# Hybrid decoder block on eight cores: the loads from the first u unit on wait for the end of z0

**Trace summary.** The page is one execution under the profiler, slowest core; times in us unless marked ns, Lnnn a source line. Parts: engine busy times, 40 slices in busy tenths (PEclk is TensorE's granted clock), DMA queues, the critical chain, the costliest instruction groups (busy, mean ns, idle before and its releaser), DMA issues.

```text
span 373.8 us, 11238 instructions; the slowest of 8 cores (361.1 to 373.8 us)
## 1 busy us (share of the span) xinstructions
PE 331.3 (89%) x5098; PEld 278.9 (75%) x5098; DVE 184.4 (49%) x368; ACT 122.8 (33%) x214; POOL 25.6 (7%) x44
## 2 busy tenths in 40 slices
PE   4999799998899999999997999969676796879991
PEld 4876688876788998899886877769676775658870
DVE  1774948374124962487247878852010562222433
ACT  3831718448522672267325455200000100000003
POOL 1031000222000100010001000000000010000000
PEclk9899989999999999999999999996898999977887
DMA  7999999899951029952999967795999999998001
GB/s 173 312 319 339 332 331 331 302 331 327 331 208 64 5 92 286 328 201 71 309 317 342 313 229 220 259 300 208 293 335 330 308 315 323 336 345 293 4 3 28
DMA packets 15983, 94.30 MB, mean 252 GB/s; under 512 B 2048, under 2 KB 2304, under 8 KB 5568
## 3 DMA queue, kind: packets, MB, share of 16 engines
q1 hardware_dynamic: 15568, 92.92, 75.6%
q10 hardware_dynamic: 368, 0.68, 0.6%
HBM read 93.32 MB, written 0.26 MB: 250 GB/s over the span
## 4 chain that ended last, share of the span: by engine, by line
PE 82%; issue 10%; ACT 2%; DVE 2%; DMA 1%; ACTq 0%; SPq 0%; POOLq 0%; POOL 0%; DVEq 0%
PE narrow L1031 34%; PE wide L1008 9%; PE wide L1010 9%; PE wide L1009 9%; PE wide L1321 5%; PE aux L1140 2%; DMA seg<-x_cols 1%; PE aux L1155 1%; PE aux L1120 1%; PE wide L986 1%; PE wide L987 1%; PE wide L988 1%; PE aux L1094 1%; PE wide L1216 1%; PE aux L1129 1%
## 5 line engine op out<-in xcount | busy, mean ns | idle before, releaser
L1031 PEld LDWEIGHTS narrow<-late,raw 128*64 128x64 f32 x1920 | 70.1, 156 | 21.4 <-issue 20.1
L1031 PE MATMUL narrow<-late,raw 128*64 128x66 f32 x1920 | 71.3, 242 | 16.2 <-issue 15.4
L610 DVE TENSOR_TENSOR wlo<-raw,whi 128x512 fp32r<-128x512 f32 x56 | 39.1, 704 | 60.4 <-ACT whi L422 60.3
L1008 PE MATMUL wide<-t,whi 128*128 128x512 f32 x144 | 59.4, 412 | 2.5 <-DVE t L628 2.5
L422 ACT ACTIVATE whi<-raw 128x512 fp32r<-128x512 f32 x56 | 34.6, 628 | 70.6 <-PE wide L1010 48.3
L1010 PE MATMUL wide<-t,wlo 128*128 128x512 f32 x144 | 57.0, 396 | 0.0
L1009 PE MATMUL wide<-t,whi 128*128 128x512 f32 x144 | 56.7, 394 | 0.0
L1031 PEld LDWEIGHTS narrow<-nwin,raw 128*64 128x64 f32 x1408 | 43.3, 139 | 8.2 <-issue 8.1
L1031 PE MATMUL narrow<-nwin,raw 128*64 128x66 f32 (+1 forms) x1408 | 45.5, 225 | 3.9 <-issue 3.9
L669 DVE SCALAR_TENSOR_TENSOR xs<-wide,par,xs 128x511 f32<-128x511 f32 (+2 forms) x60 | 40.1, 744 | 0.0
L1008 PEld LDWEIGHTS wide<-t,whi 128*128 128x128 f32 x144 | 27.5, 191 | 9.1 <-issue 3.7
(11 more groups left out here) (196 smaller groups left out, 371.2 us busy)
## 6 DMA issues: line engine op xcount, KB each, us to landing
raw<-units SPq DMA_DIRECT2D x81, 1024.0 KB, 14.0
raw<-units SPq DMA_DIRECT2D x8, 256.0 KB, 8.0
raw<-units SPq DMA_DIRECT2D x4, 512.0 KB, 13.1
seg<-x_cols SPq DMA_DIRECT2D x4, 256.0 KB, 7.2
xw<-x_cols SPq DMA_DIRECT2D x3, 256.0 KB, 8.2
v_bias<-biases SPq DMA_DIRECT2D x1, 512.0 KB, 32.9
xs<-spatial ACTq DMA_DIRECT2D x1, 264.0 KB, 3.9
xs<-spatial_b ACTq DMA_DIRECT2D x1, 264.0 KB, 4.8
```

The costliest lines, as they stand in the source:

```text
L610: V.tensor_tensor(low_unit(u)[:, part], loaded_unit(u)[:, part], high(q).bitcast(F32), ALU.subtract).then_inc(lo_ready, 1)
L1008: MM(wide[:, f, :], high(q)[:, cut], th(k, 0, S), start=first, stop=False)
L1031: ins = MM(o[t * 64:(t + 1) * 64, f * n:(f + 1) * n], weights(u, kk, f * P + t * 64, f * P + (t + 1) * 64), rows(kk), start=first and kk = ...
```

**Starting point.**

- time, median of 2 runs: 378.0 us (377.74 to 378.26)
- the profiled execution's own time: 375.88 us
- its span, core 1, the slowest (all cores): 373.8 us (361.1 to 373.8)
- mean granted TensorE clock, core 1 (core 5, the fastest): 0.942 (0.979)
- busy: PE, PEld, DVE, ACT, POOL: 89%, 75%, 49%, 33%, 7%
- chain that ended last: PE 82%, issue 10%, ACT 2%, DVE 2%, DMA 1%
- DMA: 94.30 MB, mean 252 GB/s
- GB/s from 0 to 50 us, by 10 us, core 1: 187, 305, 327, 338, 336

**Reference program.**

```python
def reference(x, ...):                      # x (1, 512, 1024), float32, one layer
    n = rms_norm(h, norm1_w[l])
    proj = n @ w_in[l]                      # z, xBC, dt, u, v and the two gates
    z, xbc, dt_raw, uv, gates = jnp.split(proj, [...], axis=-1)
    y_a = ssd_branch(z, xbc, dt_raw, ...)   # causal conv, silu, chunked scan, * silu(z), rms_norm
    y_b = sgu_branch(uv + uv_b[l], ...)     # u * (W_s v + b), lower-triangular W_s
    g_a, g_b = jnp.split(jax.nn.sigmoid(gates + b_gate[l]), 2, axis=-1)
    p_a = y_a @ w_branch[l, :SSD_D_INNER]
    p_b = y_b @ w_branch[l, SSD_D_INNER:]
    h = h + (g_a * p_a + g_b * p_b) @ w_out[l]
    n = rms_norm(h, norm2_w[l])
    up = causal_dwconv(n @ w_up[l], conv_f_w[l], conv_f_b[l])
    a_up, v_up = jnp.split(up, 2, axis=-1)
    h = h + (jax.nn.silu(a_up) * v_up) @ w_down[l]
    return rms_norm(h, final_norm_w)
```

**Change tried.** The load of u00, and with it all that are issued behind it on the same queue, waits until TensorE has finished z01, the second half of z0. Up to then the queue holds `chan`, the two B and two C units, x, `w_dt` and the small inputs, the two z0 units and X00 and X01. The waits of unit 15 and those behind it stay as they are.

```diff
@@ -320,6 +321,8 @@
             for u in range(NU):
                 if u >= LOADS:
                     sp_eng.wait_ge(units_done, HELD.get(u - LOADS, u - LOADS) + 1)
+                elif u == U["u00"]:
+                    sp_eng.wait_ge(units_done, U["z01"] + 1)
                 if u < 2:
                     for i, part in enumerate(QUARTERS):
                         k = 4 * u + i
```

**Predicted.** TensorE bounds the kernel where the change acts. Removing stall and slow work saves 4.1 us on core 1, 1.7 on core 0; taking 3.2 gives 374.8 us, between 372.2 and 378.0, within 2% at 0.92.

**Effect.** Run time went up by 1.3%.

The changed kernel takes 380.35 us (median of 11 runs) beside 376.42 us for the kernel before (10 runs); the ratio is 1.0127, with a 95% interval of 1.0072 to 1.0182. The forecast was 374.8 us, counted from 378.0 us, the median of the two runs then known; 378.0 us was also the upper end of its range. Ratios here leave out runs in which the cores of one die were held back; a median does not, and the profiled execution of the kernel before was mildly held back.

What follows compares the result with a forecast made beforehand.

Steps and rivals of the forecast that it cites:

- The stall in z01: Inside z01 TensorE stands once, 2.67 us on core 1 and 1.71 on core 0, instructions late behind full queues; removed.
- the slow stretch behind it: After the stall on core 1, clock 0.81: the change takes away 0.64 us of slow matmuls and 0.46 of slow transposes.
- The idle time of DMA: From about 38 us until z01 is over near 45.5, DMA idles some 8 us; 2.6 MB made up later.
- its way to a slower end: Delayed loads run into narrow products after 118 us, stalls with clock falls, z0 stall stays: 2 to 3 us, 380.5 us.
- the price of the delayed loads: u units wanted near 77 us, first lands near 50; 8 us of transfer made up in 110 to 120.

**Why the prediction was wrong.**

**The cause.** The change made the kernel slower because it puts off X10, the first weight unit of the second X group, which ScalarE wants long before TensorE does. ScalarE makes the high part of a quarter of X10 between two copies of cb products (small products of TensorE inside X01, whose results lie in two PSUM banks, aux). With the hold X10 landed at 68 to 77 us, ScalarE stood 9 to 12 us for it, the copy behind it freed its aux bank late, and TensorE stood 2.6 to 6.0 us inside X01, a mean of 4.6 us where it had been 0.1. With only the X10 unit loaded ahead of the hold that wait is gone and the ratio is 0.9975 (0.9937 to 1.0014), beside 1.0139 (1.0078 to 1.0199) for the change in the same rounds. With the loads late and only the splitting of X10 moved to a later place in ScalarE's and VectorE's programs, the wait was gone too, though the kernel was no faster for it (377.5 us), since TensorE then stood 3.3 to 3.4 us for ScalarE's exponentials on every core. These two runs settle both links: the late unit, and the order in which ScalarE takes its work.

**The stall in z01: right, in its cause too.** The prediction said that TensorE's stall inside z01, the second unit of z0, and the slow stretch behind it would go, and read the stall as instructions that arrive late behind full queues. They went on all eight cores. From the first C record to X00, core 1 took 8.2 us instead of 12.2 (forecast gain 4.1, measured 4.0) and core 0 took 8.2 instead of 10.2 (forecast 1.7, measured 2.0). In the mean the first matmul of X0 (X00) starts 2.3 us early. The late arrival stands in the traces, in one transfer of 16 KB on a queue marked as instructions. Before, it began 5.3 to 6.2 us after the first C record, with the change 2.3 to 3.2 us after it. Over all eight profiled executions with their eight cores, TensorE stood at this record on 26 cores (0.2 to 2.7 us), and on each of them it went on 0.8 to 1.6 us after that transfer had ended; on the 38 others the transfer had ended 1.3 us or more before the record's turn.

**The idle time of DMA: right.** The queues were let idle for some 8 us in the mean (5 to 12 by core), about as much as forecast, the transfers put off were made up from 110 to 120 us (DMA share 0.99 instead of 0.31 on core 1, 2.4 MB more), and the narrow products behind stayed in a nearly quiet stretch (0.08). Stalls of narrow products there, which the prediction named as its way to a slower end, did not come, but for one of 0.7 us on core 2.

**The step that failed: when the delayed units are wanted.** The prediction set the price of the delayed loads at nothing by looking at the first use by TensorE: "The u units are wanted only after X0, near 77 us, and the first lands near 50.". That holds for u00, the first unit behind the hold, but it asked after the first held unit and the wrong engine. ScalarE and VectorE work ahead of TensorE on the wide units, so the first held unit that an engine waits for is the seventh, X10, and its user is ScalarE. What the runs showed in place of a price of nothing is TensorE's wait of 4.6 us in the mean for ScalarE's copy. The numbers for it were at hand: six units ahead of it and itself are 7.3 MB, which at 330 GB/s take 22 us, so from a release near 46 us it lands near 68 to 70. The need was at hand too. ScalarE already waited 2 to 7 us for X10 on seven of the eight cores before the change. TensorE did not feel it, since the copy was still in time, but on core 7 the reserve had run out (0.5 us of wait), and on core 4 the copy ended at 69.24 us for a product that began at 70.98. A gain of 2.3 us at z0 brings TensorE's need for that copy forward by as much, so part of the gain could not have been kept even with X10 no later than before. With the hold ended some 4 us earlier, when TensorE had done C1, X10 landed at 67 to 70 us and TensorE still waited 1.3 us in the mean.

**The sum.** Forecast -3.2 us. Measured in the mean of the cores: -2.3 us up to X00, +6.4 us from there to the end of X01 (4.5 of wait, 1.9 at the lower clock), +4.1 us together, and +5.0 us at the last down product; the median rose by 3.9 us. The measured 380.35 us lies beside the 380.5 us that the prediction gave for its slower end. That is chance: its way there was stalls of the narrow products behind 118 us and a z0 stall that stays; of the first one of 0.7 us came on one core, and the second went. The wait that did cost the time, TensorE's for ScalarE, stood in no term of the sum and not in this way either.

**What stays open.** When TensorE's instructions are asked for stands in no trace, so that full data queues hold their transfer back is inferred: it begins about 3 us later where the DMA share is near 1.0 than where it falls. The profile does not name the engine of that queue either; the link to TensorE is the order in time on the 64 cores. The part of the 5.0 us that arises behind X01 (0.9 us) was not traced.

**What to carry to other kernels.**

Before a load is put off, list every engine that reads the unit and the place in each engine's own program where it does so. Here the first reader of the wide weights is the engine that converts them, and what stands behind that read in its program waits as well. A wait that an off-path engine already has for a unit (here 2 to 7 us of ScalarE for X10) says that this load has no reserve, whatever TensorE's first use says. In a held queue compute the landing of the unit that is wanted first, not of the first one: its place in the queue times the time of one unit (here seven units, 22 to 24 us).

**What the runs showed of the hardware.**

- A wait on one instruction of ScalarE holds all behind it: a copy whose input was ready at 64.04 us started at 73.26, right behind the instruction that waited 11.92 us for DMA. The Trainium skill, "Perfetto Trace Analysis", section "Tensor Engine Instruction (MATMUL, LD_WEIGHTS)", says: "ACT/DVE/GPSIMD are strict FIFO". The trace agrees.
- The seventh unit of a burst landed 23 us after its issue, and 7 units of 1.05 MB at the 306 GB/s of core 4 from 50 to 70 us are 24 us: it landed when about the whole burst was through. The Trainium skill, "DMA: Bandwidth & Descriptors", section "Queues, rings and completion order", says that each DMA engine takes descriptors in ring order, though a later one may finish its write before an earlier one. The landing fits the ring order; whether units finished out of order was not read from the traces.
- TensorE's stall at one fixed record of z01, 1.4 to 2.7 us on all cores with a DMA share near 1.0, goes with a late transfer of 16 KB of instructions: TensorE went on 1.2 to 1.6 us after it had ended. With the change the transfer began 2.3 to 3.2 us after the first C record, instead of 5.3 to 6.2, and the stall was gone. The Trainium skill, "Runtime: NRT & Kernel Launch", section "Instruction fetch mechanics", calls the cost of crossing a 16 KiB boundary of the instruction stream mostly hidden. With the change the trace agrees; with the queues full it did not: up to 2.7 us showed.
- After 5.49 us without work TensorE went on at a granted clock of 0.50, which is 1.2 GHz, and the same cb product took 1.97 instead of 1.00 us. After 2.56 us without work, on core 3, the granted clock stayed at 1.00 and the product took 1.11 us.
